# Two RWKV-7 layers: value transposes by identity less 1/64, no mean step in the group norm, and one mask array fewer

## The diff under test

The identity that transposes the values is replaced by the identity less 1/64, a third slice of `ID2`, so that `VT` holds values without their head mean. The group norm's `mean` step goes: on TensorE two products with the matrix of head sums, on VectorE two operations that subtract a 64th of them from `YA`. ScalarE's square `msq` now waits for `YA` itself. The wait of the first `ab` of a pair on the mean step becomes a wait on `mod_read`. The array `MAB` and its load go; step `L` multiplies by -1 and by the strict mask of `MSC` in one operation instead.

```diff
-              "y3", "ks", "mean", "r4", "ksb", "msq", "r5", "rate0", "packA", "var", "rate1", "r6", "ab", "L", "spread", "r7", "varb", "norm", "gated")
+              "y3", "ks", "r4", "ksb", "msq", "r5", "rate0", "packA", "var", "rate1", "r6", "ab", "L", "spread", "r7", "varb", "norm", "gated")
...
-        ID2 = sb("ID2", [P, 2, CH])
+        ID2 = sb("ID2", [P, 3, CH])
...
-        MAB = sb("MAB", [P, 2, CH])
...
                 for c in range(T // CH):
                     for rows in H2:
-                        mm = pe.matmul((SQB, YB)[c // 6][rows, (c % 6) * CH:(c % 6 + 1) * CH], VB[rows, c * CH:(c + 1) * CH], ID2[rows, 0, :],
+                        mm = pe.matmul((SQB, YB)[c // 6][rows, (c % 6) * CH:(c % 6 + 1) * CH], VB[rows, c * CH:(c + 1) * CH], ID2[rows, 2, :],
                                        start=True, stop=True)
...
             if step == "ab":
 
-                if s == 0:
-                    if J:
-                        pe.wait_ge(yc_ready, J)
-                elif mods:
+                if mods and q:
                     pe.wait_ge(mod_read, q)
...
-                elif step == "mean":
-                    pe.wait_ge(y_all, J + 1)
-                    if mods:
-                        pe.wait_ge(mod_read, J * NSG + NSG)
-                    two(SC, YA).then_inc(mean_full, 1)
...
                 elif step == "msq":
-                    act.wait_ge(yc_ready, J + 1)
+                    act.wait_ge(y_all, J + 1)
                     act.activation(TT[:, 0, :], YA[:, :], ACT.Square).then_inc(ysq_ready, 1)
...
-                elif step == "mean":
-                    v.wait_ge(mean_full, J + 1)
-                    for h, b in enumerate(SC):
-                        t = C.mark(v.scalar_tensor_tensor(YA[:, tok(h)], b[:, 0:HALF], -1.0 / HEAD, YA[:, tok(h)], ALU.mult, ALU.add))
-                    C.wait(t)
-                    v.sem_inc(yc_ready, 1)
...
-                    C.link(v.tensor_tensor(DN[:, d, :, :], SC[1 - d][:, 0:GT].rearrange("p (c t) -> p c t", c=GC), bc(MAB[:, d, :], GC), ALU.mult))
+                    C.link(v.scalar_tensor_tensor(DN[:, d, :, :], SC[1 - d][:, 0:GT].rearrange("p (c t) -> p c t", c=GC), -1.0, bc(MSC[:, 1 - d, 0, :], GC),
+                                                  ALU.mult, ALU.mult))
...
-    mab = -strict[:, ::-1, :]
...
-    id2 = np.stack([eye, 2 * eye], 1)
+    id2 = np.stack([eye, 2 * eye, eye - np.float32(1.0 / HEAD)], 1)
```

More of the change, by code:

```diff
@@ L268, in trunk_program @@
         y_all = sem("y_all")
-        mean_full = sem("mean_full")
-        yc_ready = sem("yc_ready")
         ysq_ready = sem("ysq_ready")
@@ L1014, in norm @@
                 if n == 0:
-                    pe.wait_ge(const_ready, 176)
+                    pe.wait_ge(const_ready, 160)
                     for k in range(KT):
@@ L1235, in act_between @@
                     act.copy(TT[:, 1, :].rearrange("p (x e) -> p x e", e=HEAD), RT[:, 1, :].unsqueeze(2).to_broadcast([P, 12, HEAD])).then_inc(var_b, 1)
-                elif step not in ("q", "bonus", "mean", "varb", "norm", "gated"):
+                elif step not in ("q", "bonus", "varb", "norm", "gated"):
                     act_chunk(act, J, NSG - 1, step)
@@ L1369, in _ @@
             C = Chain(act, act_c, PER["act"])
-            for dst, src in ((K1[:, 0:3, :], "k1"), (MSC, "msc"), (ID2, "id2"), (MAB, "mab"), (MST, "mst"), (NG, "ng"),
+            for dst, src in ((K1[:, 0:3, :], "k1"), (MSC, "msc"), (ID2, "id2"), (MST, "mst"), (NG, "ng"),
                              (MB, "mb"), (VRW, "vrw"), (MU, "mu"), (EPSV, "eps"), (SEL, "sel")):
@@ L1393, in norm @@
                     act.wait_ge(x_ready, 16 * KT)
-                    act.wait_ge(const_ready, 176)
+                    act.wait_ge(const_ready, 160)
                     for k in range(KT):
@@ L1992, in _ @@
             v.tensor_scalar(CT[:, :, :], CE[:, :, :], 0.5, None, ALU.mult).then_inc(sc_ready, 1)
-            v.wait_ge(const_ready, 176)
+            v.wait_ge(const_ready, 160)
             C.link(v.tensor_copy(ID2B[:, :], ID2[:, 0, :]))
@@ L2156, in constants @@
     sel = (np.arange(P)[:, None] % 32 == np.arange(2)[None, :]).astype(np.float32)
-    return {**out, "sel": sel, "k1": k1, "msc": msc, "id2": id2, "mab": mab, "mst": mst, "eps": eps}
+    return {**out, "sel": sel, "k1": k1, "msc": msc, "id2": id2, "mst": mst, "eps": eps}
 def _chan(x):
```

## What the kernel has to compute

```python
def step(S, inp):
    r_t, w_t, k_t, v_t, a_t, b_t = inp
    sa = jnp.einsum('dbhij,dbhj->dbhi', S, a_t)
    S = S * w_t[..., None, :] + sa[..., None] * b_t[..., None, :] + v_t[..., None] * k_t[..., None, :]
    return S, jnp.einsum('dbhij,dbhj->dbhi', S, r_t)
...
y = jnp.transpose(ys[:, 0] + jnp.flip(ys[:, 1], axis=0), (1, 0, 2, 3))
mean = jnp.mean(y, axis=-1, keepdims=True)
var = jnp.mean(jnp.square(y - mean), axis=-1, keepdims=True)
y = ((y - mean) * lax.rsqrt(var + GN_EPS)).reshape(B, L, E) * gn_w + gn_b
bonus = jnp.einsum('blhn,dblhn,hn->blh', r.reshape(B, L, H, N), k_d.reshape(2, B, L, H, N), r_k.astype(f32))
y = y + (bonus[..., None] * v.reshape(B, L, H, N)).reshape(B, L, E)
```

## The kernel as it stood

| | |
|---|---|
| time, median of 3 runs | 3824.39 us (3821.23 to 3828.82) |
| profiled execution | 3830.26 us, span 3828.5 us |
| TensorE matmul busy | 3369.4 us (88%) |
| VectorE busy | 2094.1 us (55%) |
| ScalarE busy | 1155.9 us (30%) |
| mean granted TensorE clock | 0.94 of full speed |

### Profiler output for the unedited kernel

The page is one execution under the profiler, slowest core; times in us unless marked ns, Lnnn a source line. Parts: engine busy times, 40 slices in busy tenths (PEclk is TensorE's granted clock), DMA queues, the critical chain, the costliest instruction groups (busy, mean ns, idle before and its releaser), DMA issues. The chain is left out here.

```text
span 3828.5 us, 93888 instructions
## 1 busy us (share of the span) xinstructions
PE 3369.4 (88%) x41284; PEld 2426.7 (63%) x41284; DVE 2094.1 (55%) x4085; ACT 1155.9 (30%) x2840; POOL 0.2 (0%) x4
## 2 busy tenths in 40 slices
PE   5999899888889799999988999499998899889978
PEld 4566776776776656666655555355667766776665
DVE  1454554554455336778762699625555655565442
ACT  3123343333333233333320210212233333333330
POOL 0000000000000000000000000000000000000000
PEclk8999999999999899999998999599999999999989
DMA  4111211111121131011002111031100000000003
GB/s 174 55 47 47 70 35 47 59 44 44 53 70 32 68 108 47 31 34 50 28 28 92 47 50 55 8 102 34 35 15 15 15 20 13 15 15 20 24 14 109
DMA packets 65667, 178.91 MB, mean 47 GB/s; under 512 B 9088, under 2 KB 22400, under 8 KB 65280
## 3 DMA queue, kind: packets, MB, share of 16 engines
q1 hardware_dynamic: 53328, 143.95, 11.4%
q10 hardware_dynamic: 11952, 29.10, 2.0%
HBM read 157.30 MB, written 15.73 MB: 45 GB/s over the span
## 5 line engine op out<-in xcount | busy, mean ns | idle before, releaser
L1722 DVE SCALAR_TENSOR_TENSOR RBF<-bank,ID 128x256 bf16<-128x256 f32 x480 | 192.7, 421 | 396.6 <-PE bank L636 389.9
L979 PE MATMUL bank<-BY,W 128*128 128x384 f32 x1024 | 346.4, 498 | 39.8 <-DVEq L1788 27.1
L843 PE MATMUL bank<-BH,W 128*128 128x384 f32 x1024 | 342.5, 489 | 3.9 <-ACT HX L1279 3.3
L979 PEld LDWEIGHTS bank<-BY,W 128*128 128x128 f32 x1024 | 197.1, 195 | 174.7 <-DVEq L1788 28.2
L843 PEld LDWEIGHTS bank<-BH,W 128*128 128x128 f32 x1024 | 191.4, 191 | 134.4 <-issue 14.0
L1080 PE MATMUL bank<-BH,W 128*128 128x384 f32 x768 | 250.4, 487 | 0.3 <-ACT BH L1431 0.3
L979 PE MATMUL bank<-BZ,W 128*128 128x384 f32 x640 | 213.4, 497 | 16.9 <-DVE BZ L2051 16.9
L1768 DVE SCALAR_TENSOR_TENSOR CACC<-CU,CV,CACC 128x798 f32<-128x798 f32 x232 | 224.1, 1040 | 0.0
L1080 PEld LDWEIGHTS bank<-BH,W 128*128 128x128 f32 x768 | 145.6, 190 | 104.6 <-ACT BH L1431 3.5
L796 PE MATMUL bank<-BD,W 128*128 128x384 f32 x512 | 199.0, 511 | 12.5 <-DVEq L1584 12.5
L755 PE MATMUL bank<-BH,W 128*128 128x384 f32 x512 | 206.8, 533 | 1.2 <-ACTq L1452 1.2
(11 more groups left out here) (294 smaller groups left out, 6355.3 us busy)
## 6 DMA issues: line engine op xcount, KB each, us to landing
W<-in_mod_w SPq DMA_DIRECT2D x96, 512.0 KB, 3.5
W<-in_rw_w_in SPq DMA_DIRECT2D x68, 512.0 KB, 3.5
W<-in_hy_w_in SPq DMA_DIRECT2D x32, 512.0 KB, 3.7
x_scratch<-BX ACTq DMA_DIRECT2D x32, 384.0 KB, 3.9
W<-in_cf_w_in SPq DMA_DIRECT2D x24, 512.0 KB, 3.3
W<-in_rw_w_out SPq DMA_DIRECT2D x16, 512.0 KB, 3.8
W<-in_hy_w_out SPq DMA_DIRECT2D x8, 512.0 KB, 3.6
W<-in_cf_w_out SPq DMA_DIRECT2D x8, 512.0 KB, 3.8
```

What stands on the lines that cost most here:

```text
L843: mm = pe.matmul(pj(h), W[:, s, k, :], BH[:, k, tok(h)], start=(k == 0), stop=(k == KT - 1))
L979: mm = pe.matmul(pj(h), lhs(k), rhs(k, h), start=(k == 0), stop=(k == nk - 1))
L1722: v.scalar_tensor_tensor(RBF[:, d, :, :], xout(d), -1.0, bc(ID2[:, 1 if r < NBF else 0, :], GC), ALU.mult, ALU.add).then_inc(ir_ready, 1)
```

## Measured

Change in run time: -0.54%.

The changed kernel takes 3807.05 us (median of 6 runs, 3797.65 to 3814.54) against 3827.82 us for the kernel before in the same comparison (6 runs, 3821.23 to 3838.26): ratio 0.9946, 95% interval 0.9926 to 0.9965. In a second comparison, of 5 runs, the ratio was 0.9947 (0.9933 to 0.9962). It is faster by about 0.5%. The profiled execution took 3806.59 us; mean granted clock 0.941 (0.940 before).

The account below looks back on a forecast made before the run. TensorE was taken to set the pace at the seams, a serial chain at layer ends. 14 seams x 0.81 = 11.3 us plus 5.8 us at two ends made 17 us, so 3807 us, 8 times in 10 between 3797 and 3818.

Parts of the forecast that it names:

- the mean step's two products: At each seam between two pairs: they stand in TensorE's unbroken run and take 1.37 us of it.
- Only 0.81 of the products' 1.37 us come back at a seam: Key norm's spread waits for ScalarE's broadcast copy, so it starts 0.81 us earlier; 14 seams give 11.3 us.
- The end of a layer: Last pair of each layer: the square could start 2.9 us earlier; two layers give 5.8 us.
- the clock as the way to lose: Whole kernel: new gaps cost TensorE granted clock, 0.94 now; losing half a per cent eats the sum, 3826 us.
- Later waits taking back what seams gain: Next pair: a later wait takes back the seams' gain, only layer ends count, 3818 us; no separate chance given.
- Nothing for the mask and the constant load: Masking operation keeps its size and operands' place; nothing counted for it or for one constant load.

## Looking back

### Why the prediction was right, and where its sum was off

It said 3807 us with a range of 3797 to 3818 and 0.8 for faster; the changed kernel took 3807.05 us, 0.9946 of the kernel before in that comparison and 0.9947 in a second one. The first number is closer than the terms deserve: the forecast took 17 us off 3824.39 us, the median of three runs, while in the comparison the kernel before took 3827.82 us, so that 20.8 us came off (13 to 28 us by the interval).

**Main cause: the mean step's two products stood in TensorE's unbroken run at every seam, 1.37 us each time. Right, and shown.** A seam is the stretch between two pairs from the last group's copy into `YA` to the first product of the norm; there are 14. With the mean step alone taken out of the kernel before (the mean then being left out of the norm) the ratio was 0.9954 (0.9940 to 0.9969) and a seam fell from 11.91 to 11.10 us, as in the whole change; with the mask part alone it was 1.0002 and the seam stayed. With the two products put back as dead work the seam went back to 11.9 us; with the two subtractions put back instead it stayed at 11.10. So it is TensorE's time, and not the chain over VectorE, that is worth something there: 14 seams, 11.3 of the 20.8 us.

**Only 0.81 of the products' 1.37 us come back at a seam, because the spread of the key norm then waits for ScalarE's copy. Right to the hundredth.** 14 seams gave 0.80 or 0.81 us each, 11.3 us. Of the rest, half a microsecond by the forecast, 0.26 us show as a wait of TensorE, and the remainder in the projection and the spread, which overlap less in the record than before. The bound was tested with a single dead product: 0, 1 and 2 products gave seams of 11.10, 11.26 and 11.91 us. The first fits almost whole into the time that the copy's end leaves, the second costs its length.

**The end of a layer, 2.9 us each, 5.8 us: the term of the sum that was mis-sized.** It measured 2.22 and 1.61 us, 3.8 us together. The chain did lose 2.73 us at the end of layer 3, but the next thing on it, the head sums of the squares, took 2.65 us instead of 1.53: granted clock 0.52 for 0.94, that is 1.2 GHz where it had been nearly all 2.4 GHz. With dead products in the gap, beside the square, the head sums ran at a clock of 1.00 in 1.40 us, and both ends took 7.0 us instead of 7.6 and 7.7. It shows in all profiles together: in the eight ends where TensorE ran no product between the copy into `YA` and the head sums, the granted clock fell to 1.2 GHz 1.6 to 2.8 us behind the copy, every time; of the eight with one or two products there, it fell 5.1 to 6.0 us behind it in six and 1.7 us behind it in two (one of them with the whole mean step in place, where the end took 11.39 us). The Trainium skill, "TensorE: Matmul & The Clock Gate", Part 1, says that the array's clock has these two levels and follows how busy it has been; these rows agree on the levels, and on the rest but for those two ends. The prediction did name the clock as the way to lose, but as a loss over the whole span; the mean granted clock stayed (0.940 and 0.941), and what was lost shows at single places.

**Later waits taking back what seams gain: held to be a rival, and partly true.** The rival was that a later wait of the next pair takes back what a seam gains. In five pairs of layer 3 the seams gave 4.0 us, but the whole stretch was 622.61 us before, 622.59 us with the mask part alone, and 621.31 and 624.61 us in two profiles of the change. What took it back was only in part waits, as the rival had it: in the two profiles TensorE idled 1.4 and 2.2 us more between the seams and its products took 1.4 and 3.8 us more. Among these the score products took 39.47 and 40.40 us for 36.96: a low stretch of the clock, no longer than before in the first profile, fell on more of them. It goes with the pairs' period: with the two products put back as dead work the seams, the stretch (622.67 us) and the score products (36.64 us) were as before. With one product put back, seams of 11.26 us, the stretch took 619.25 us, so a shorter seam is not lost by rule. No run held the clock still, so how much of the idle time hangs on it stays open.

**Nothing for the mask and the constant load: right.** The operation takes 417 ns before and 418 ns in the run that changed it alone, and that run's ratio was 1.0002.

**What stays open.** Seams and ends make 15.1 us, 0.9960, and layer 3 gave part of that back; the two comparisons say 0.9946 and 0.9947. Their intervals (0.9926 to 0.9965 and 0.9933 to 0.9962) still hold 0.9960, so the change itself does not show that the other 5 us came off. With the two dead products, though, seams and ends account for 0.9987 and the measured ratio was 0.9969 (0.9954 to 0.9983), so there something else did. The traces point to layer 0 without naming a cause. From its first seam to its end it took 944.5 us before and 942.7 us with the mask part alone, but 927.8 and 934.7 us in two profiles of the change, 15.8 and 8.9 us less than the mean of those two, where seven seams and an end account for 7.7 and 7.8 us. These two profiles are of one kernel; the first had 87 us at 1.2 GHz in layer 0 and the second 114 us, and TensorE was busy 822.0 and 830.3 us, so what sets them apart goes with the clock. With the mean step alone taken out, and even with the two products put back (935.2 us), layer 0 was shorter than its seams and end explain by 6 to 7 us; with one product or the subtractions put back, by 1 to 2 us. TensorE's idle time between the seams of layer 0 was 103.9 and 101.8 us in the kernel before and with the mask part alone, and 96.4 to 100.5 us in the six other profiles; no single wait accounts for that.

The wait of a pair's first `ab`, which the change moved too, was put back in no run. In the traces its products start 8.57 us behind the copy into `YA` before and 7.77 us now, 0.80 us less like all behind the spread, and after the same pause of 0.55 us, so nothing points to it.

So the agreement between 3807 and 3807.05 us is in part luck: the kernel before was 3.4 us slower in the comparison than the forecast's base, the layers' ends gave 2.0 us less than forecast and layer 3 took its seams' gain back, and something not located, most likely in layer 0, gave more.

### What to carry to other kernels

Where one engine runs without a break, work taken out of it is worth its length only up to the next thing that another engine still has to deliver; that limit can be read from the trace of the kernel before by asking when the input of each later instruction is ready (here 0.81 of 1.37 us, as measured). A step on a serial chain with little other work should be priced with the clock that its followers will see: a gap left on TensorE can make the products behind it slower, and here even useless work in the gap was worth 0.6 to 0.7 us at each layer's end. Look at places of the trace that hold the changed work and at those that don't: they may move as much as the first, and a total that fits the forecast does not show that the terms did.

### Not expected of the hardware

Useless products on TensorE made a chain shorter: both layer ends took 7.00 us with two dead products beside the square, 7.57 and 7.74 us without, since in layer 3 the twelve small products behind them took 1.40 us at a granted clock of 1.00 instead of 2.65 us at 0.52.

In layer 3 of the kernel before, low stretches of the clock fell on the score products of a pair's second step group in a pattern that repeated every second pair, 3.15 and 2.50 us by turns (granted clock 0.60 and 0.76); with seams 0.81 us shorter it was 3.57 and 3.07 us (0.53 and 0.62) in the same two pairs, and five pairs took 2.5 us more for the scores of all groups. With two dead products, which put the 0.81 us back, the pattern was back too: 3.13 and 2.48 us in these two pairs, and 36.64 us for the scores of all groups where the kernel before took 36.96.
